# Two transformer blocks with a routed mixture of experts: third expert weight set in other ring slots, routing table read earlier, another order of the 36 expert steps, first norm's shift and scale as columns

**Profiler page.** The page is one execution under the profiler, slowest core; times in us unless marked ns, Lnnn a source line. Parts: engine busy times, 40 slices in busy tenths (PEclk is TensorE's granted clock), DMA queues, the critical chain, the costliest instruction groups (busy, mean ns, idle before and its releaser), DMA issues.

```text
span 1896.3 us, 30481 instructions
## 1 busy us (share of the span) xinstructions
PE 1742.5 (92%) x12786; PEld 1259.4 (66%) x12786; DVE 920.3 (49%) x1339; ACT 666.9 (35%) x941; POOL 499.0 (26%) x360
## 2 busy tenths in 40 slices
PE   5999999999879889999999979899997979979998
PEld 2899997786544334444434457678886749968887
DVE  4376923666622112112112278464447775765453
ACT  3445346443301111111111255454334443335342
POOL 1387877100034444444444300000000001400000
PEclk9999999999779999999999989899998989989999
DMA  9554451156669999999999553155544400024442
GB/s 365 186 188 178 179 182 64 67 225 252 269 234 396 419 388 408 376 375 397 354 395 388 190 199 135 62 199 199 199 178 155 177 23 26 4 90 174 178 175 93
DMA packets 64700, 414.49 MB, mean 219 GB/s; under 512 B 20324, under 2 KB 20340, under 8 KB 24256
## 3 DMA queue, kind: packets, MB, share of 16 engines
q0 software_dynamic: 37536, 218.09, 28.8%
q1 hardware_dynamic: 26624, 192.95, 27.6%
q10 hardware_dynamic: 416, 1.66, 0.2%
HBM read 549.98 MB, written 2.10 MB: 291 GB/s over the span
## 4 chain that ended last, share of the span: by engine, by line
PE 76%; DVE 10%; DMA 6%; issue 4%; ACT 2%; POOL 1%; POOLq 0%; ACTq 0%; DVEq 0%
PE ps L1131 11%; PE ps L825 10%; PE ps L827 9%; PE ps L826 9%; PE ps L1150 6%; PE ps L863 5%; PE ps L865 5%; PE ps L864 5%; DMA arena<-in_moe_dn,arena 3%; PE ps L881 3%; PE ps L1503 3%; PE ps L1164 2%; DMA ring<-in_moe_dn,arena 1%; PE ps L1117 1%; DVE ring_lo L2305 1%
## 5 line engine op out<-in xcount | busy, mean ns | idle before, releaser
L826 PE MATMUL ps<-ring_lo,arena_r 128*128 128x512 f32 x888 | 349.1, 393 | 0.0
L1131 PE MATMUL ps<-arena 128*32 128x512 f32 (+1 forms) x1008 | 229.1, 600 | 6.3 <-DMA arena<-in_moe_gu,arena 3.6
L1131 PE MATMUL ps<-ring,arena 128*32 128x512 f32 (+1 forms) x608 | 220.6, 597 | 1.7 <-DMA ring<-in_moe_gu,arena 0.3
L865 PE MATMUL ps<-arena_r,ring_lo 128*128 128x256 f32 x768 | 217.3, 283 | 0.0
L825 PE MATMUL ps<-arena_r 128*128 128x512 f32 x528 | 209.5, 397 | 2.7 <-DVE arena_r L2331 2.7
L827 PE MATMUL ps<-arena_r 128*128 128x512 f32 x528 | 206.2, 390 | 0.0
L826 PEld LDWEIGHTS ps<-ring_lo,arena_r 128*128 128x128 f32 x888 | 169.2, 191 | 33.5
L2305 DVE TENSOR_TENSOR ring_lo<-ring,arena_r 128x2048 fp32r<-128x2048 f32 x66 | 150.7, 2291 | 75.2 <-ACT arena_r L1690 75.0
L1690 ACT ACTIVATE high<-ring 128x2048 fp32r<-128x2048 f32 x62 | 118.6, 1915 | 116.5 <-PE ps L863 71.7
L863 PE MATMUL ps<-arena_r,high 128*128 128x256 f32 x528 | 150.9, 286 | 2.4 <-DVE ring_lo L2305 1.3
L864 PE MATMUL ps<-arena_r,high 128*128 128x256 f32 x528 | 149.4, 283 | 0.0
(11 more groups left out here) (482 smaller groups left out, 3561.7 us busy)
## 6 DMA issues: line engine op xcount, KB each, us to landing
ring<-in_weights SPq DMA_DIRECT2D x183, 1024.0 KB, 4.8
arena<-in_ln POOLq DMA_DIRECT2D x2, 1024.0 KB, 5.3
arena<-in_lora POOLq DMA_DIRECT2D x1, 1152.0 KB, 5.5
arena<-in_x POOLq DMA_DIRECT2D x1, 1024.0 KB, 12.6
h_rows<-arena ACTq DMA_DIRECT2D x1, 1024.0 KB, 12.9
arena<-in_bands POOLq DMA_DIRECT2D x1, 1024.0 KB, 12.6
arena<-in_rw_kk_ka POOLq DMA_DIRECT2D x2, 512.0 KB, 7.6
arena<-in_rw_w0a POOLq DMA_DIRECT2D x1, 1024.0 KB, 5.4
```

The lines of the kernel that those rows point to most:

```text
L826: pe.matmul(dst, hi, rest, start=False, stop=False, skip_group_check=True)
L865: mm = pe.matmul(dst, rest, hi[:, k, :], start=False, stop=(k == count - 1))
L1131: mm = pe.matmul(pb("moe", mu("gu", i))[at, :], x_cols[:, k, at], gu_w[s % SETS][:, k * 512:(k + 1) * 512], start=(k == 0), stop=(k == KC ...
```

**Starting point.**

- median of 3 runs: 1901.43 us (1899.91 to 1905.48)
- the profiled execution: 1898.11 us, span of the profile 1896.3 us
- TensorE matmul: busy 1742.5 us, 92%
- VectorE: busy 920.3 us, 49%
- ScalarE: busy 666.9 us, 35%
- GpSimd: busy 499.0 us, 26%
- mean granted TensorE clock: 0.962 of full speed
- HBM read: 549.98 MB

**Computes.**

```python
mod = jax.nn.silu(c) @ w_ada[l] + b_ada[l]                 # c: (1, 1024), six rows of 1024
sh1, sc1, g1, sh2, sc2, g2 = jnp.split(mod[:, None, :], 6, axis=-1)
h = layer_norm(x) * (1.0 + sc1) + sh1                      # x: (1, 256, 1024)
mix = hybrid_mixer(h, ...)                                 # h @ w_in: z, xbc, dt, sc, gates, then SSD and convolutions
x = layer_norm(ALPHA * x + g1 * mix) * ln1_g + ln1_b
h = layer_norm(x) * (1.0 + sc2) + sh2
ffn = moe_ffn(h, ...)                                      # below
x = layer_norm(ALPHA * x + g2 * ffn) * ln2_g + ln2_b
# then a second block: attention with pooling, ffn, rwkv7 time mix, ffn
...
def moe_ffn(...):                                          # 64 experts, width 256, 8 for each of 256 tokens
    scores = jax.nn.sigmoid(hf @ router_w)
    ... # four of eight groups of experts, then the eight best experts of a token
    gate = gate / jnp.sum(gate, axis=-1, keepdims=True) * ROUTED_SCALE
    def expert_block(args):
        xb, e = args
        return (jax.nn.silu(xb @ w_gate[e]) * (xb @ w_up[e])) @ w_down[e]
    routed = segment_sum(yb * row_gate[:, None], row_tok, ...)
    shared = (jax.nn.silu(hf @ sh_gate) * (hf @ sh_up)) @ sh_down
    return routed + shared
```

**Change tried.**

- Set 2 of the routed weights takes ring slots 3, 4 and 5, and set 5 takes slots 0, 1 and 2 (before, the other way round); the waits for freed slots follow.
- TensorE issues the sum of extra slots ahead of the partial sums of the gate row (`gate2b`), and the sum of bases ahead of their spread sum; the shared down product waits for banks 4 and 5 only before its second half; VectorE makes the shared hidden rows between later routing operations; the addresses of rows (`x_at`) are made ahead of the product of `same` and `gsel`.
- The 36 steps have another order (8 solo, 16 mixed, 12 narrow as before).
- For `ada1`, the normed `x` is turned without modulation. The modulation's partial sums are reduced to columns (four matmuls of one column each), their bias comes as columns with `c`, and scale and shift are applied to the turned chunks with a scalar for each partition. The first `z` tile is split in quarters, and the first `z` product waits quarter by quarter.

The diff, cut to its core:

```diff
-ORDER = [{"S": "solo", "X": "mixed", "Z": "narrow"}[c] for c in "SZSZXXXSZXXXXSZZSZXXXXSZZSZXXXXSZZXZ"]
+ORDER = [{"S": "solo", "X": "mixed", "Z": "narrow"}[c] for c in "SSZSZSZXXXZZZZXXXXXSZSZZZSZSXXXXXXXX"]
...
-        small_at = starts([("c", 8), ("st", 24), ("mv", 4), ("ms", 2), ("sq", 32), ("rs", 32), ("dt", 64), ("dA", 64),
+        small_at = starts([("c", 24), ("st", 24), ("mv", 4), ("ms", 2), ("sq", 32), ("rs", 32), ("dt", 64), ("dA", 64),
...
-        ring_sets = {2: 0, 5: 3}
+        ring_sets = {2: 3, 5: 0}
 
         def ring_set(s):
             return ring[:, ring_sets[s]:ring_sets[s] + 2, :].rearrange("p s n -> p (s n)")
 
         gu_w = [buf(9, 2), buf(7, 2), ring_set(2), spare.rearrange("p s n -> p (s n)"), buf(5, 2), ring_set(5)]
-        dn_w = [buf(11), buf(12), ring[:, 2, :], twin[:, 0:TW], buf(13), ring[:, 5, :]]
+        dn_w = [buf(11), buf(12), ring[:, 5, :], twin[:, 0:TW], buf(13), ring[:, 2, :]]
         x_rows = [buf(4)[:, 0:D], buf(4)[:, D:2 * D], buf(0)[:, 0:D]]
         x_cols = buf(0)[:, D:2 * D].rearrange("p (k n) -> p k n", n=P)
...
-            pool.dma_start(sml("c", 8), a["c"]).then_inc(sem("c_in"), 16)
+            pool.dma_start(sml("c", 24), a["c"]).then_inc(sem("c_in"), 16)
...
-            for s in (0, 1, 2):
+            for s in (3, 4, 5):
...
-            for s in (3, 4, 5):
+            for s in (1, 2):
...
+                    if half or not by_quarter:
+                        split(stage, tile + half)
                     for t in range(NT):
                         for k in range(4 * half, 4 * half + 4):
+                            if by_quarter and t == half == 0:
+                                by_quarter(k)
                             if quarter_ready and t == k % 2 == 0:
                                 quarter_ready(k // 2)
...
                         pe.wait_ge(sem(f"hid{t}"), 1)
                     partial("gate2b", 0)
-                    pe.wait_ge(sem("marks"), 3)
-                    sum_extra()
-                    spread_sum("gate2b", 0)
                     pe.wait_ge(sem("marks"), 4)
                     sum_bases()
-                    banks_read()
+                    spread_sum("gate2b", 0)
+                    banks_read((0, 1, 2, 3, 6, 7))
                     turn_hidden(0, 0, False)
                     turn_hidden(0, 1, False)
                     down(0, 2, 0, 0, True, True)
                     row_table()
+                    banks_read((4, 5))
                     down(0, 2, 0, 1, True, True)
                     return
...
                         used(mm, stage, 2 * u)
-                        for half in range(2):
+                        for half in range(0 if stage == "ada1" else 2):
+                            pe.wait_ge(sem("b_ada_in"), 16)
                             r = ADA_ROWS[stage] + 2 * u + half
                             pe.matmul(dst[32 * half:32 * half + 32, 256 * half:256 * half + 256],
...
 
             pe.wait_ge(sem("c_cols"), 1)
             pe.wait_ge(sem("const_in"), 16)
-            pe.wait_ge(sem("b_ada_in"), 16)
-            modulation("ada1")
-            modulated(pe, "ada1", 0)
+
+            def column_sums(u):
+
+                was_read(pe, "ada1", 2 * u)
+                claim(pe, "ada1", 2 * u + 1)
+                for j in range(4):
+                    mm = pe.matmul(pb("ada1", 2 * u + 1)[:, j:j + 1], ada_parts[:, u % 2, j * P:(j + 1) * P],
+                                   ones[:, 0:1], start=True, stop=True, skip_group_check=True)
+                    if j == 0:
+                        carry(mm)
+                filled(mm, "ada1", 2 * u + 1)
+
+            partial("ada1", 0)
+            partial("ada1", 1)
+            column_sums(0)
+            column_sums(1)
+            partial("ada1", 2)
+            pe.wait_ge(sem("x_normed"), 2)
             turn_half("h1T", 0)
-            spread_sum("ada1", 3)
-            modulated(pe, "ada1", 1)
             turn_half("h1T", 1)
+            column_sums(2)
+            partial("ada1", 3)
+            column_sums(3)
 
             def four_chunks(stage):
...
 
+            def half_of_h1(half):
+                pe.wait_ge(sem("h1_lo"), 4 * half + 4)
+
+            def quarter_of_z(k):
+                if k < 3:
+                    pe.wait_ge(sem("z0_split"), k + 1)
+                else:
+                    split("z", 0)
+
             for u in range(4):
-                product_tok("z", (hT_hi, h1_lo), 2 * u, 2 * u, ready=four_chunks("h1T"))
+                product_tok("z", (hT_hi, h1_lo), 2 * u, 2 * u, ready=half_of_h1, by_quarter=None if u else quarter_of_z)
             pe.wait_ge(sem("params1_in"), 80)
             stack("dt", sp_param("dt_w", 256).rearrange("p (k m) -> p k m", m=HEADS), HEADS, (hT_hi, h1_lo))
             for n in range(16):
...
             step(fn(sml("sq", 8), sml("c", 8), ACT.Silu), "c_silu")
             root(2)
-            partial_sums("ada1", 0, 1, 2, 3)
-            round_tile("z", 0)
-            hT_parts("h1T")
+            def h1_rounded(half):
+
+                for c in range(4 * half, 4 * half + 4):
+                    if c % 2:
+                        was_read(act, "h1T", c // 2)
+                    else:
+                        act.wait_ge(sem("h1_whole"), c // 2 + 1)
+                    fn(hT_hi[:, c, :], h1_whole[:, c, :], ACT.Copy).then_inc(sem("hT_hi"), 1)
+
+            partial_sums("ada1", 0, 1)
+            h1_rounded(0)
+            partial_sums("ada1", 2, 3)
+            loaded(act, "z", 0)
+            s = slot("z", 0)
+            for k in range(4):
+                cols = slice(512 * k, 512 * k + 512)
+                fn(hi_of("z", 0)[:, cols], ring[:, s, cols], ACT.Copy).then_inc(sem("z0_hi" if k < 3 else f"w_hi{s}"), 1)
+            h1_rounded(1)
             round_tiles("z", 1, 2)
...
                             weighed(0, t)
 
-                    placed(weigh, lambda: hidden(0, 0))
-                    hidden(0, 1)
-                    return
+                    placed(weigh)
+                    return hidden
                 one(0, 0, first=True)
                 one(1, 1)
                 with dve.Fori(1, count // 2) as i:
...
             step(dve.tensor_copy(c_cols, spread(sml("sq", 8), 32)), "c_cols")
             dve.wait_ge(sem("x_in"), 16)
-            layer_norm(h_tok, x)
-            modulation("ada1")
-            rest_of_tile("z", 0)
+            layer_norm(h_tok, x, name="x_normed")
+
+            def h1_columns(half):
+
+                for n, one in enumerate((1.0, 0.0)):
+                    i = 4 * half + 2 * n + 1
+                    full(dve, "ada1", i)
+                    step.read(stt(out=h1_cols[:, 8 * n + 4 * half:8 * n + 4 * half + 4], in0=pb("ada1", i)[:, 0:4],
+                                  scalar=one, in1=sml("c", 4, 8 + 8 * n + 4 * half), op0=A, op1=A), "ada1", i)
+
+            def h1_sums(half):
+
+                for c in range(4 * half, 4 * half + 4):
+                    if c % 2 == 0:
+                        full(dve, "h1T", c // 2)
+                    ins = ts(h1_whole[:, c, :], pb("h1T", c // 2)[:, c % 2 * T:(c % 2 + 1) * T], h1_cols[:, c:c + 1],
+                             h1_cols[:, 8 + c:9 + c], M, A)
+                    if c % 2:
+                        read(ins, "h1T", c // 2)
+                    else:
+                        ins.then_inc(sem("h1_whole"), 1)
+
+            def h1_rest(half):
+
+                for c in range(4 * half, 4 * half + 4):
+                    hT_hi_seen[0] += 1
+                    dve.wait_ge(sem("hT_hi"), hT_hi_seen[0])
+                    tt(h1_lo[:, c, :], h1_whole[:, c, :], hT_hi[:, c, :].bitcast(F32), S).then_inc(sem("h1_lo"), 1)
+
+            def z0_rest(k):
+
+                s, cols = slot("z", 0), slice(512 * k, 512 * k + 512)
+                if k < 3:
+                    dve.wait_ge(sem("z0_hi"), k + 1)
+                else:
+                    dve.wait_ge(sem(f"w_hi{s}"), splits("z", 0))
+                tt(ring_lo[:, s, cols], ring[:, s, cols], hi_of("z", 0)[:, cols].bitcast(F32),
+                   S).then_inc(sem("z0_split" if k < 3 else f"w_split{s}"), 1)
+
+            h1_columns(0)
+            h1_sums(0)
             full(dve, "h1T", 3)
-            hT_parts("h1T", lo=3)
+            h1_rest(0)
+            h1_columns(1)
+            z0_rest(0)
+            h1_sums(1)
+            for k in range(1, 4):
+                z0_rest(k)
+            h1_rest(1)
             rest_of_tiles("z", 1, 2)
             for u in range(3):
                 rest_ahead("z", u, 8)
...
+            shared_hidden(0, 0)
             dve.wait_ge(sem("h2_stored"), 16)
             iota = route[:, ROUTE["iota"]:ROUTE["iota"] + P]
             step(tt(same_pair, rows(iota[:, 0:STEPS], 16), spread(pair_no, STEPS), ALU.is_equal))
             step(tt(row_mark, same_pair, spread(route[:, ROUTE["row"]:ROUTE["row"] + 16], STEPS), M))
+            shared_hidden(0, 1)
             for half in range(2):
```

(30 more changed lines are left out.)

**Estimate beforehand.** The prediction took the kernel to be bound by TensorE's wait at the start and by nearly full TensorE and transfers in the routed experts: 1901 - 8 (start) - 8 (routed table) - 11 (order) = 1874 us, range 1858 to 1890 us.

**Effect.** The edit saved 0.79% of the run time.

The changed kernel takes 1887.26 us (median of 6, 1883.96 to 1891.91) against 1903.08 us of the kernel before, timed beside it: a ratio of 0.9921, 95% interval 0.9900 to 0.9942, or 15 us less. The profiled execution has a span of 1885.5 us, 10.8 us less than before.

What follows compares the result with a forecast made beforehand.

Steps and rivals of the forecast that it cites:

- the start: Before the first projection: no bias wait, turns from about 22 us, no full-row modulation; projection starts near 30 us, -8 us.
- the term of the third weight set: Before the routed experts: early slots fill idle transfers; with the row table first, the first routed step starts 8 us earlier, -8 us.
- the new order of the 36 steps: In the routed experts: a new step order recovers 11 of 45 us of waits for weights.
- a lead built by single sets early and overflow sets late: Routed steps: single sets early and first mixed steps, which carry overflow sets, later build a lead; reason for the 11 us.
- these waits at 45 us: Routed experts: 36 steps of about 13.8 us on TensorE are 497 of 542 us, leaving 45 us of waits for weights.
- the first gather was to finish alone in about 4 us: Before the first routed step: without the third set's load beside it, the row gather takes about 4 us, from 9.65.
- Reading the row table first: Before the routed experts: gate product put behind the row table; with the third set's early slots, one term of -8 us.
- 6 to 7 us of the forecast: At the start: column sums, scale and shift, roundings and split quarters remain, an estimated 6 to 7 us.
- The far forecast: Routed steps: transfers idle while six sets are full early, and double steps in rows make TensorE wait; all 27 us lost, 1908 us.

**Why the prediction held in its range, with one of three terms wrong.**

The forecast was 1901 - 8 - 8 - 11 = 1874 us, with a range of 1858 to 1890 us. The time was 1887.26 us, near the upper end of that range, and 15 us (0.79%) below the kernel before where 27 us had been foreseen. Of the 12 us that are missing 8 are the start, which brought nothing; the rest is the term of the third weight set, which brought less than it was given.

**The main cause of the gain is the new order of the 36 steps.** With the old order alone put back, the changed kernel took 0.9978 of the kernel before (interval 0.9961 to 0.9996) instead of 0.9921 (0.9900 to 0.9942): 0.57%, 11 us of the 15. The forecast had 11 us for it, and that the two agree so well is partly luck: the intervals leave some 6 to 16 us (an estimate), and the reason given was only partly right. It named a lead built by single sets early and overflow sets late. A third order, which is the old one but for its last nine steps and ends with mixed steps, reached 0.9942 (0.9923 to 0.9961): by the medians the end of the order carries about 7 of the 11 us, and the remaining 4 are not separated from the noise.

With the old order the transfers run dry at the end. The share of the DMA engines was 0.53, 0.63 and 0.08 in the three 10 us stretches from 1040 us, and GpSimd's queue, which carries the expert sets, moved 3.2 MB in the last 43 us of the routed steps (5.6 MB in the kernel before); with the new order it moved 11.0 MB in the last 38 us. Both figures hold the same 1 MB that is no expert's. The total of that queue (218.1 MB) is the same, so capacity at the end was lost before. The last step of the old order, a narrow one, also needs a buffer that the step before still holds: TensorE then waited 6.7 us for that load, and 2.4 us in the trace of the kernel before. With mixed steps last there is no such load. TensorE's waits for set loads in the routed steps fit this, in one trace of each kernel: they add up to 31.4 us in the kernel before and 31.5 us with the old order back, against 10.4 us in the changed kernel and 19.8 to 24.6 us in the four others with the new order. The largest of these waits, for loads of down weights into the arena (total us, times, longest), before and in the changed kernel:

```profile
PE ps L1150 <- DMA arena<-in_moe_dn,arena: 18.0, 5, 5.2
PE ps L1156 <- DMA arena<-in_moe_dn,arena: 7.2, 4, 3.2
```

The forecast had put these waits at 45 us, as what 36 steps of 13.8 us leave of 542. The trace of the kernel before has 31.4 us of them, with TensorE busy for 506.9 us. Which waits turned into how much time stays argued, since other waits took part of their place: the changed kernel's own trace has 13.0 us of TensorE waiting for ScalarE's copies of turned rows, and TensorE's idle time in all was 35.5 and 44.0 us with the old order and 31.7 to 35.9 us with the new.

**The third weight set in early slots moved the first step as was said, and brought less at the end.** Before, GpSimd waited 23.4 us for ring slots that come free behind the shared down product before it issued that set, and the first row gather stood behind it. Now the set is issued at 509.6 instead of 533.3 us, fills DMA time that was idle (share 0.00 at 525 to 530 us before, 0.98 after), and the first routed step starts at 532.9 instead of 545.6 us. With the old slots back, the step started 8.2 us later and the kernel took 0.9950 of the time before (0.9926 to 0.9974) instead of 0.9921, which is 5.5 us, with intervals that overlap. The forecast took a start that is 8 us earlier as 8 us off the end. The step started 12.7 us earlier, and less came out: with the old order put back, that start and all other parts of the change together were worth 0.22%, 4 us. The likely reason, which no run isolates, is that from there to the end TensorE and the transfers are nearly full, and six buffers cap the lead: in the changed kernel the share fell to 0.71 at 545 to 555 us and to 0.76 at 900 to 950 us, where loads waited for a buffer and not for the channel. One step of this term did not come: the first gather was to finish alone in about 4 us. In three of the kernels that have the early slots it took 9.1 to 10.2 us, with the DMA engines full beside it; in the changed kernel it had landed at most 7.2 us after its issue.

**Reading the row table first was worth nothing that the runs can see.** The forecast put it with the set as one term. With the old order of those small operations back, the gather was issued 3.1 us later, but the first step came only 1.0 us later, since in these two traces it stands behind the gate table (in three others it waited for the gather), and the time was 0.9906 (0.9877 to 0.9935) of the kernel before, no slower than the changed kernel.

**The term that failed is the start: 8 us foreseen, none measured.** The forecast held that partial sums without the bias wait, turns of unmodulated rows from about 22 us, and scale and shift as columns would start the first projection near 30 us. It ran without a gap from 39.2 us (38.3 before), and with the full rows put back the kernel took 0.9925 (0.9901 to 0.9948) of the time before against 0.9921. The forecast costed the operations that remain, and left out the order in which TensorE and ScalarE have them, and the arrival of the weights. Two things stood in the way.

The first is the order behind the turns. TensorE had its fourth partial sum behind the turns and behind a column sum. That column sum waited for a ScalarE copy, which stood behind four roundings that needed the turns: TensorE idled from 29.35 to 31.04 us, the fourth sum ended at 33.9 us, and its columns came at 36 us. With that sum and ScalarE's four copies put first, and nothing else changed, the projection ran without a gap from 35.97 us and the product behind it started at 80.7 instead of 84.7 us. Before the change that product started at 83.5 us, so even this order makes the columns worth 2.7 us and not 8. These are single traces: in five kernels with the changed start the product began at 83.0 to 87.6 us.

The second is the time before the turns. The rows were normed at 21.6 us, but the turns began only at 27.4 us in the changed kernel and at 28.5 us with the sums put first, because TensorE had column sums and partial sums of the modulation in its queue ahead of them. Those are paced in part by their weights: in both kernels TensorE waited for weight tiles between the partial sums, in the second until 27.5 us for the last one, while the DMA engines were busy throughout (share 1.01 to 1.02 in each 5 us from 5 to 35 us). From the turns to the projection it then took 7.5 us, close to the 6 to 7 us of the forecast. So most of what is still missing lies before the turns: with the bias wait gone, the modulation's last partial sum ahead of them began at 27.5 us, and at 29.2 us before. Turns ahead of the later sums were not tried.

The Trainium skill, "PSUM — Partial Sum Buffer", section "Engine vs sequencer instructions", says that the queues of ScalarE, VectorE and GpSimd are strictly first in, first out. The trace agrees: the sum's copy, whose input was ready at 27.4 us, ran at 30.41 us, right behind the roundings.

**What misled between prediction and runs.** Two traces, one of each kernel, gave 542.3 us for the 36 steps before and 544.5 us after, and hence the theory that the order is worth nothing. In five traces of kernels with the same new order this stretch took 532.8 to 544.5 us (532.8 with the sums put first at the start, 535.6 with the old slots, 536.4 with the old small operations, 540.2 with full rows, 544.5 in the changed kernel), and in the two with the old order 542.3 and 549.7 us. One profile cannot weigh 11 us in a stretch that spreads by 12. Between the shortest and the longest of the five, TensorE's busy time differs by 7.9 us (501.1 and 509.0 us) and its idle time by 3.9 us; what made them differ is open. The far forecast, 1908 us through transfers left idle early and long rows of double steps, did not come: the early idle time is in the changed kernel's trace (share 0.71 at 545 to 555 us) and so are waits of TensorE (41.0 us busy of 50 at 700 to 750 us, 45.9 before), but the time as a whole is shorter.

**What to carry to other kernels.**

When compute and transfers are both nearly full, look at the share of the DMA engines in the last stretch before the end: transfers that are done early there are capacity that was wasted, and here an order of work whose last steps need no buffer of the step just before kept them full. See by queue whose bytes they are, since the next stage's loads can fill the same engines. Do not count an earlier start of a stage in full when both engines are nearly full to its end: here the first step came 12.7 us earlier, and all parts but the order together brought 4 us. Before a term is credited for shorter work in a prologue, write down what each engine has in its queue ahead of the critical operation, and when its weights arrive: here a partial sum and a copy behind the turns and four roundings cost 2 to 4 us of a prologue of 39, and the turns stood some 6 us behind sums that waited for tiles. And read an effect of under 1% from several executions, not from one trace of each kernel.

**What the runs showed of the hardware.**

The clock took part in the start. Granted clock of TensorE by stretch (the columns of the stretches above), of the changed kernel:

```profile
30.00:35.00 5.00, 3.19 (x27) 1.67 (x27) 1.55 (x6) 1.85 (x5) 0.00 (x0) 1.00 1.02 424
35.00:40.00 5.00, 2.61 (x12) 1.84 (x13) 4.09 (x9) 4.52 (x9) 2.69 (x5) 0.76 1.00 415
40.00:45.00 5.00, 5.00 (x15) 3.91 (x14) 5.00 (x7) 2.63 (x2) 0.00 (x0) 0.56 0.72 275
```

It fell from 1.00 (2.4 GHz) to the half (1.2 GHz) while TensorE stood between its short pieces of work at 35 to 39 us, and came back at 44.3 us, with the product running without a gap from 39.2 us; in the kernel before, it was back at 41.5 us, with the product running from 38.3 us. At the lower level the 512-column matmuls of `z` followed each other at 0.43 us, at the higher one at 0.23 us. So a late return is paid for in the first matmuls: in the stretch at 40 to 45 us the changed kernel had 15 matmuls, the kernel before 20, and the kernel with the sums put first, which had begun 3.3 us earlier, 23. The level varies between kernels with one and the same start: with the old order of steps back it was 0.50 from 35 to 45 us, and the product behind `z` started at 87.6 us.

A load issued by GpSimd's indirect DMA keeps that engine for 0.99 us and the next follows 0.30 us later, whether it brings an expert or nothing: all set loads of the changed kernel have means of 0.988 to 0.990 us. The eight loads of a narrow step, two experts and two overflow sets, so take about 10 us of issue; in the changed kernel one such group ran from 908.2 to 918.3 us.
